# A two-layer decoder trunk: norms by token halves between the layers, and quarter-wise signals from the last scatter of the experts

**Trace summary.** One profiled execution on the slowest core, in us unless ns is written; L12 is line 12 of the kernel. 1 busy time (PEld: TensorE's weight loads), 2 busy tenths in 40 slices (PEclk: granted clock), 3 DMA queues, 4 the chain that ended last, 5 costly groups with the idle time before them and its releaser, 6 DMA issues.

```text
span 735.7 us, 10933 instructions
## 1 busy us (share of the span) xinstructions
PE 688.6 (94%) x4542; PEld 394.0 (54%) x4542; DVE 254.8 (35%) x709; ACT 166.4 (23%) x356; POOL 69.2 (9%) x56
## 2 busy tenths in 40 slices
PE   7999897989789999997999899999999989999996
PEld 4464454545533343334888689876654654333332
DVE  2127676424521122003344855433352532111101
ACT  2011534331102121112321542120121201221110
POOL 0001112000110000000000331110321011000000
PEclk9999999899989999999899999999999999999999
DMA  8979333003549999999106060060014649999971
GB/s 297 298 205 389 128 113 114 1 1 118 198 137 394 395 395 395 393 393 386 55 1 229 1 229 3 3 211 20 1 51 179 233 139 334 392 397 395 393 286 60
DMA packets 77026, 153.80 MB, mean 209 GB/s; under 512 B 13488, under 2 KB 15152, under 8 KB 76848
## 3 DMA queue, kind: packets, MB, share of 16 engines
q1 hardware_dynamic: 74096, 142.60, 53.7%
q0 software_dynamic: 2880, 10.49, 3.8%
HBM read 149.94 MB, written 3.15 MB: 208 GB/s over the span
## 4 chain that ended last, share of the span: by engine, by line
PE 75%; DMA 11%; DVE 6%; ACT 4%; issue 2%; SPq 1%; POOL 0%; DVEq 0%; ACTq 0%; POOLq 0%
PE bank L660 14%; PE bank L1068 11%; PE bank L1852 9%; DMA ring<-in_w_expert_in 7%; PE bank L683 6%; PE bank L645 6%; PE bank L1124 4%; PE bank L1190 4%; PE bank L1214 4%; PE bank L2017 4%; PE bank L637 2%; ACT work L1757 2%; DMA token_rows<-work 2%; DMA work<-token_rows,slot_token 1%; DMA ring<-in_w_in_even 1%
## 5 line engine op out<-in xcount | busy, mean ns | idle before, releaser
L660 PE MATMUL bank<-ring,work 128*64 128x512 f32 x512 | 114.9, 602 | 6.7 <-DMA ring<-in_w_expert_in 3.0
L1068 PE MATMUL bank<-hT,ring 128*128 128x256 f32 x384 | 90.7, 392 | 2.5 <-DVE work L1401 2.5
L660 PEld LDWEIGHTS bank<-ring,work 128*64 128x64 f32 x512 | 39.1, 139 | 80.3 <-issue 80.3
L1068 PEld LDWEIGHTS bank<-hT,ring 128*128 128x128 f32 x384 | 73.2, 195 | 14.2 <-DVE work L1401 3.4
L1852 PE MATMUL bank<-ring,hT 128*128 128x512 f32 (+1 forms) x192 | 78.6, 564 | 1.5 <-DMA ring<-in_w_in_even 1.5
L867 DVE TENSOR_TENSOR work<-work,bank 128x256 f32<-128x256 f32 x16 | 6.7, 422 | 201.7 <-ACT work L458 201.7
L683 PE MATMUL bank<-ring,work 128*64 128x512 f32 x256 | 58.5, 599 | 1.4 <-ACT work L460 1.4
L645 PE MATMUL bank<-work 128*128 128x512 f32 x128 | 57.8, 595 | 1.4 <-ACT work L464 1.4
L1852 PEld LDWEIGHTS bank<-ring,hT 128*128 128x128 f32 x192 | 35.7, 190 | 37.0 <-issue 35.3
L371 POOL TENSOR_TENSOR rstd<-rstd,const 128x1 f32<-128x1 f32 (+5 forms) x12 | 18.6, 1548 | 273.1 <-DVE rstd L361 265.2
L464 ACT ACTIVATE work<-bank 128x512 f32<-128x512 f32 x32 | 19.1, 597 | 88.0 <-PE bank L683 88.0
(11 more groups left out here) (310 smaller groups left out, 804.4 us busy)
## 6 DMA issues: line engine op xcount, KB each, us to landing
ring<-in_w_expert_in SPq DMA_DIRECT2D x32, 2048.0 KB, 18.8
ring<-in_w_expert_out SPq DMA_DIRECT2D x16, 2048.0 KB, 19.1
ring<-in_w_in_odd SPq DMA_DIRECT2D x8, 2048.0 KB, 19.6
ring<-in_w_in_even SPq DMA_DIRECT2D x5, 2048.0 KB, 10.5
ring<-in_w_out_even SPq DMA_DIRECT2D x2, 2048.0 KB, 15.9
ring<-in_w_out_odd SPq DMA_DIRECT2D x2, 2048.0 KB, 8.4
token_rows<-work POOLq DMA_DIRECT2D x4, 512.0 KB, 4.3
const<-in_tables SPq DMA_DIRECT2D x1, 1135.0 KB, 10.4
```

Of the source, the lines that this page charges most:

```text
L660: done = pe.matmul(bank[2][halves[e], :], picked[:, kt, halves[e]], by_k(slots[e])[:, kt, :], start=(kt == 0), stop=(kt == KT - 1))
L1068: last = pe.matmul(bank[b % 2][:, 0:T], by_k(n % SLOTS)[:, k, p * P:(p + 1) * P], hT[:, k, :], start=(k == 0), stop=(k == KT - 1))
```

**Old kernel.**

- median of three runs: 742.86 us (739.28 to 743.45)
- the profiled execution: 737.51 us, its span 735.7 us
- TensorE busy, share of the span: 94%
- VectorE, ScalarE, GpSimd: 35%, 23%, 9%
- chain that ended last: TensorE, DMA, VectorE, ScalarE: 75%, 11%, 6%, 4%
- mean granted TensorE clock: 0.981

**Computes.**

```python
def rms_norm(x, gain):
    y = x * lax.rsqrt(jnp.mean(x * x, axis=-1, keepdims=True) + 1e-6)
    return y * gain

def hierarchical_moe(h, ...):                       # h: 256 x 1024
    # top-1 group of 4, then top-2 experts of that group; gates: 256 x 16, two nonzero a row
    for grp in range(4):
        gu = jnp.einsum('nd,edf->nef', xt, w_ein[sl])
        act = jax.nn.silu(gu[..., :256]) * gu[..., 256:] * gates[:, sl, None]
        y = y + jnp.einsum('nef,efd->nd', act, w_eout[sl])
    return y

def reference(x, ...):
    for layer in range(2):
        h = rms_norm(x, norm_mix[layer])
        x = x + (even_mixer if layer == 0 else odd_mixer)(h, ...)   # each begins with h @ w_in
        h = rms_norm(x, norm_ffn[layer])
        x = x + hierarchical_moe(h, ...)
    return x
```

**Patch.** The last scatter now gives a signal for each quarter, inside its branch, token half by token half; the matmul of zeros behind the branches is gone (the crowded branch gets four such matmuls of its own). VectorE adds a quarter as soon as its signal is there, and the stores of the output follow in the same order. Squares, inverse roots, scaling and turning over go by token halves, and so do the copies into `hT` with the gains. The first projection of each mixer waits for one half of `hT` at a time. The matmuls of zeros ahead of the second layer's norm are 20, not 50.

```diff
-        WARM = {"mix norm": 50, "router": 20, "places": 4, "rows": 34}
+        WARM = {"mix norm": 20, "router": 20, "places": 4, "rows": 34}
...
# TensorE, the norm
             if l:
                 keep_warm(pe, WARM["mix norm"], 3 * l)
-            pe.wait_ge(S["scaled"], TT * (nth(l, "mix") + 1))
-            turn_in(pe, "turned", xn)
-            pe.wait_ge(S["hT_act"], 4 * (l + 1))
-            pe.wait_ge(S["hT_dve"], 4 * (nth(l, "mix") + 1))
+            for t in range(TT):
+                pe.wait_ge(S["scaled"], TT * nth(l, "mix") + t + 1)
+                for k in range(KT):
+                    last = pe.transpose(bank[2 * t + k // 4][:, (k % 4) * P:(k % 4 + 1) * P],
+                                        xn[:, t, k * P:(k + 1) * P], ident)
+                    if k % 4 == 3:
+                        last.then_inc(S["turned"], 1)
+
+        def normed_half(pe, l, t):
+
+            pe.wait_ge(S["hT_act"], TT * l + t + 1)
+            pe.wait_ge(S["hT_dve"], hT_dve_count(l, "mix") + t + 1)
...
# TensorE, end of the branch of the experts
                 pe.wait_ge(S["pair_out_ready"], (l + 1) * NE)
-                scatter(1)
+                for t in range(TT):
+                    for c in range(2):
+                        pe.matmul(bank[4 + 2 * c + t][:], turned_pair[:, 1, 2 + t, :],
+                                  pair_out[:, c * 512:(c + 1) * 512], start=False, stop=True,
+                                  skip_group_check=True).then_inc(S["experts_done"], 1)
...
             either(pe, l, routed_only, everything)
-            pe.matmul(bank[7][:, 256:512], zeros, finite, start=False, stop=True,
-                      skip_group_check=True).then_inc(S["experts_done"], 1)
...
# VectorE, the additions
-            eng.wait_ge(S["experts_done"], l + 1)
-            for c in range(2):
-                for t in range(TT):
+            for t in range(TT):
+                for c in range(2):
+                    eng.wait_ge(S["experts_done"], 4 * l + 2 * t + c + 1)
                     eng.tensor_tensor(x[:, t, c * 512:(c + 1) * 512], ...
...
# VectorE, the norm
-            inverse_root(eng, f"mix{l}", rstd[:, 0:TT], ss[:, 0:TT], 1.0 / D)
             for t in range(TT):
+                eng.wait_ge(S["squared"], squared_count(l, "mix") + t + 1)
+                root_argument(eng, rstd[:, t:t + 1], ss[:, t:t + 1], 1.0 / D)
+            for t in range(TT):
+                eng.wait_ge(S["root_ready"], ROOTS.index(f"mix{l}{t}") + 1)
                 eng.tensor_scalar(xn[:, t, :], x[:, t, :], rstd[:, t:t + 1], None, ALU.mult).then_inc(
                     S["scaled"], 1)
-            for k in (2, 3, 6, 7):
-                eng.wait_ge(S["turned"], 4 * nth(l, "mix") + k // 2 + 1)
-                eng.tensor_scalar(hT[:, k, :], bank[k // 2][:, (k % 2) * T:(k % 2 + 1) * T],
-                                  gainT[:, g0 + k:g0 + k + 1], None, ALU.mult).then_inc(S["hT_dve"], 1)
+            for t in range(TT):
+                eng.wait_ge(S["turned"], 4 * nth(l, "mix") + 2 * t + 2)
+                eng.tensor_tensor(hT[:, 4:8, t * P:(t + 1) * P], bank[2 * t + 1][:].rearrange("p (k t) -> p k t", k=4),
+                                  gain, ALU.mult).then_inc(S["hT_dve"], 1)
...
# ScalarE copies hT[:, 0:4] the same way, four copies of 128 columns for each half.
# First projection of layer 1
             for c in range(4):
+                if c % 2 == 0:
+                    normed_half(pe, 1, c // 2)
                 for k in range(KT):
```

More of the change, by code:

```diff
@@ L355, in build @@
         n_small = [0]
-        ROOTS = ["mix0", "heads12", "kc", "fox0", "fox1", "ffn00", "ffn01", "mix1", "o0", "o1", "ffn10", "ffn11"]
+        ROOTS = ["mix00", "mix01", "heads12", "kc", "fox0", "fox1", "ffn00", "ffn01", "mix10", "mix11", "o0", "o1", "ffn10", "ffn11"]
         def root_argument(eng, to, of, mean):
@@ L394, in nth, with hT_dve_count @@
             return 2 * l + (f == "ffn")
+        def hT_dve_count(l, f):
+            return 6 * l + (TT if f == "ffn" else 0)
         def squared_count(l, f):
@@ L400, in norm_act @@
         def norm_act(eng, l):
-            first = l == 0
-            if not first:
-                eng.wait_ge(S["x_added"], 2 * TT * nth(l, "mix"))
             for t in range(TT):
-                if first:
+                if l == 0:
                     eng.wait_ge(S[f"x_landed{t}"], 16)
+                else:
+                    eng.wait_ge(S["x_added"], 4 * TT * l - 2 * TT + 2 * (t + 1))
                 if t:
@@ L411, in norm_act @@
                                accum_out=ss[:, t:t + 1]).then_inc(S["squared"], 1)
-            g0 = l * KT
             eng.wait_ge(S["rows_turned_out"], 2)
-            for k in (0, 1, 4, 5):
-                eng.wait_ge(S["turned"], 4 * nth(l, "mix") + k // 2 + 1)
-                eng.activation(hT[:, k, :], bank[k // 2][:, (k % 2) * T:(k % 2 + 1) * T], ACT.Copy,
-                               scale=gainT[:, g0 + k:g0 + k + 1]).then_inc(S["hT_act"], 1)
+            eng.wait_ge(S["squared"], squared_count(l, "mix") + TT)
+            for t in range(TT):
+                eng.wait_ge(S["turned"], 4 * nth(l, "mix") + 2 * t + 1)
+                for k in range(4):
+                    last = eng.activation(hT[:, k, t * P:(t + 1) * P], bank[2 * t][:, k * P:(k + 1) * P], ACT.Copy,
+                                          scale=gainT[:, l * KT + k:l * KT + k + 1])
+                last.then_inc(S["hT_act"], 1)
         def norm_ffn_act(eng, l):
@@ L488, in warm @@
                 pe.matmul(bank[7][:, 0:256], tile[:, 0:P], tile, start=True, stop=True)
-        def turn_in(pe, name, src):
-            for g in range(4):
-                for i in range(2):
-                    for t in range(TT):
[L495 to L498, removed]
         def norm_pe(pe, l):
@@ L519, in router_logits @@
             def router_logits(t, k0, k1):
-                pe.wait_ge(S["hT_dve"], 4 * nth(l, "ffn") + 2 * t + k1 // 4)
+                pe.wait_ge(S["hT_dve"], hT_dve_count(l, "ffn") + 2 * t + k1 // 4)
                 for k in range(k0, k1):
@@ L626, in everything @@
                     outputs(i, MOE_STEP - 1, 1)
+                for t in range(TT):
+                    for c in range(2):
+                        pe.matmul(bank[4 + 2 * c + t][:, 256:512], zeros, finite, start=False, stop=True,
+                                  skip_group_check=True).then_inc(S["experts_done"], 1)
                 for name, n in (("rows_turned", NE), ("pair_turned", PAIRS)):
@@ L703, in moe_pe @@
             either(pe, l, routed_only, everything)
-            pe.matmul(bank[7][:, 256:512], zeros, finite, start=False, stop=True,
-                      skip_group_check=True).then_inc(S["experts_done"], 1)
         def norm_dve(eng, l):
-            eng.wait_ge(S["squared"], squared_count(l, "mix") + TT)
-            inverse_root(eng, f"mix{l}", rstd[:, 0:TT], ss[:, 0:TT], 1.0 / D)
             for t in range(TT):
+                eng.wait_ge(S["squared"], squared_count(l, "mix") + t + 1)
+                root_argument(eng, rstd[:, t:t + 1], ss[:, t:t + 1], 1.0 / D)
+            for t in range(TT):
+                eng.wait_ge(S["root_ready"], ROOTS.index(f"mix{l}{t}") + 1)
                 eng.tensor_scalar(xn[:, t, :], x[:, t, :], rstd[:, t:t + 1], None, ALU.mult).then_inc(
                     S["scaled"], 1)
-            g0 = l * KT
-            for k in (2, 3, 6, 7):
-                eng.wait_ge(S["turned"], 4 * nth(l, "mix") + k // 2 + 1)
-                eng.tensor_scalar(hT[:, k, :], bank[k // 2][:, (k % 2) * T:(k % 2 + 1) * T],
-                                  gainT[:, g0 + k:g0 + k + 1], None, ALU.mult).then_inc(S["hT_dve"], 1)
+            gain = gainT[:, l * KT + 4:l * KT + 8].unsqueeze(2).to_broadcast([P, 4, P])
+            for t in range(TT):
+                eng.wait_ge(S["turned"], 4 * nth(l, "mix") + 2 * t + 2)
+                eng.tensor_tensor(hT[:, 4:8, t * P:(t + 1) * P], bank[2 * t + 1][:].rearrange("p (k t) -> p k t", k=4),
+                                  gain, ALU.mult).then_inc(S["hT_dve"], 1)
         def join_and_route(eng, chain, l):
@@ L1689, in _ @@
             for m in range(2 * TT):
-                c, t = divmod(m, TT)
+                t, c = divmod(m, 2)
                 sp.wait_ge(S["x_added"], 2 * TT * (2 * LAYERS - 1) + m + 1)
@@ L1698, in _ @@
         def _(pool):
-            root_pool(pool, "mix0", rstd[:, 0:TT])
+            for t in range(TT):
+                root_pool(pool, f"mix0{t}", rstd[:, t:t + 1])
             root_pool(pool, "heads12", rstd[:, 0:TT * 12])
@@ L1712, in _ @@
             if LAYERS > 1:
-                root_pool(pool, "mix1", rstd[:, 0:TT])
+                for t in range(TT):
+                    root_pool(pool, f"mix1{t}", rstd[:, t:t + 1])
                 gdn_pool(pool)
@@ L1848, in project @@
                             pe.wait_ge(S["forget_landed"], 16)
+                    if c == 0:
+                        normed_half(pe, 0, t)
```

**Predicted.** One chain between the layers was taken as the bound: additions signalled only behind the branch, then norms. Savings of 4.8 us there and 2.4 us at the end make 7.2; 742.86 - 7.2 = 735.7 us, between 731.5 and 740.

**Outcome.** The kernel now needs 1.3% less time.

The changed kernel takes 730.2 us (median of four runs, 726.14 to 731.81). The kernel before, with a fourth run beside it, has a median of 741.07 us (733.49 to 743.45). The ratio is 0.9867, with a 95% interval of 0.9824 to 0.9909: some 10 us less, and between 6.7 and 13 (the two medians by themselves give 0.9853). Ratios and intervals leave out executions more than 1.5% slower than the fastest of their kernel (three of the ten runs of the changed kernel with 50 matmuls of zeros, one of the ten with the norms whole, one of the 30 of the kernel before), while the medians in us hold all runs. The profiled execution took 730.24 us, its span 728.4 us against 735.7.

What follows compares the result with a forecast made beforehand.

Steps and rivals of the forecast that it cites:

- where the bound was, and where it went: Between the layers: additions under the scatter, ending near 336.7 us; TensorE's leaving of the branch and 20 matmuls become the bound.
- 4.8 us to the first work of layer 1: Passage from layer 0's last scatter: layer 1 starts near 345.0 us in place of 349.8, 4.8 us sooner.
- The 20 matmuls, put at 3.7 us: Ahead of layer 1's norm: matmuls of zeros from near 339.0 to about 342.7 us, at a granted clock of 0.57.
- the clock only as a danger: TensorE at 1.2 GHz from 343 to 359 us gives 4.5 us back; with another 4 us instruction stop, 744 us.
- 2.4 us at the end: Kernel's end: three of four additions run under the scatter, the last begins with its end, 2.4 us sooner.
- the start, which I had put at nothing: Kernel's start: the first projection waited for weights, so nothing changes there.
- the two terms: Passage between the layers and kernel's end: 4.8 + 2.4 = 7.2 us saved.

Runs made afterwards that it cites:

- second comparison: The changed kernel itself, unaltered, timed again in more rounds against the kernel before: 727.16 us against 737.48, ratio 0.9858 (0.9800 to 0.9917).

**Why the prediction was off, and where it was right.**

**What happened.** The changed kernel is faster by 1.3% (interval 0.9% to 1.8%), and in a second comparison by 1.4%. The main cause is the passage from layer 0 to layer 1: from the end of the last scatter of the experts to the fourth projection block it took 32.40 us and takes 25.42, and 25.27 in a second trace. The 232 us behind it, up to the experts of layer 1, are as long as before.

| kernel (one trace each) | scatter's end to small products, us | to fourth block, us | products and three blocks over their full-rate time, us | granted clock, scatter's end to fourth block |
|---|---|---|---|---|
| before | 14.07 | 32.40 | 3.25 | 0.84 |
| before, 20 matmuls of zeros | 15.38 | 33.62 | 3.17 | 0.80 |
| quarter signals, 20, norms whole | 10.16 | 28.53 | 3.29 | 0.82 |
| changed, but 50 | 13.43 | 28.51 | 0 | 0.88 |
| changed, but signal behind the branch | 10.45 | 25.53 | 0 | 0.93 |
| changed | 8.61 | 25.42 | 1.74 | 0.87 |
| changed, second trace | 10.19 | 25.27 | 0 | 0.86 |

(The small products are the 128 matmuls of 8 columns at the start of layer 1's mixer; a block is 16 records of its first projection. Last column but one: the durations of the small products and of the first 48 block records, less 3.83 and 10.56 us, the shortest that the traces have.)

**Right: where the bound was, and where it went.** I said that the additions, signalled only behind the branch, and the norms bound the passage, that they would run under the scatter, and that TensorE's leaving of the branch with its 20 matmuls of zeros would be the new bound. The changed kernel's trace shows it: scaled data at 338.6 us, matmuls of zeros until 341.44, no gap after. Two bounds stood almost level before: the scaled data came 10.78 us after the scatter, the end of the matmuls of zeros 10.41. So moving one alone can't let turning over start sooner. With the matmuls cut to 20 and nothing else it started at 10.73 us, and the ratio was 1.0023; with everything changed but 50 matmuls kept it started at 11.60 us, and the ratio was 0.9954 (0.9906 to 1.0002). The trace of that kernel reached the fourth block 3.9 us sooner than before all the same, of which 3.25 lie in the small products and the blocks. Beside the cut to 20, the quarter signals or the halves of the norms alone each bring the small products from 15.38 us to 10.16 and 10.45. At the start of the kernel the first projection waited for weights before and after, as I said.

**Right in mechanism: 4.8 us to the first work of layer 1.** I had TensorE leave the branch 3.0 us after the scatter, then 20 matmuls of zeros, then turning over, 9.0 us in all; it was 8.4 in the first trace and 9.9 in the second (13.8 before). The 20 matmuls, put at 3.7 us, took 3.77 and 4.45.

**Wrong: the clock only as a danger.** I read that the projection blocks ran at a granted clock of 0.50 before, took that time as the same on both sides, and named the clock only as the strongest way to lose. It went the other way. The small products and the first three blocks were 3.2 to 3.3 us over their full-rate time in the three kernels that do the norms whole, and 0 to 1.7 us in the four traces of kernels with norms by halves. So the 4.8 us were mis-sized: to the fourth block the passage gives 7.0, which is 5.46 up to the small products and 1.52 in the small products and the three blocks, and in the second trace 3.88 and 3.25.

In other words I charged the half rate twice. Before, the slow matmuls of zeros ran beside the chain of additions and norms, and the 3.25 us in the products and blocks were all that the half rate cost. Now the matmuls of zeros are on the path. I put 20 of them at 3.7 us, an estimated 1.6 us over their full-rate time (33 took 3.42 us at a granted clock of 1.00, from 343 us on in the kernel before, so 20 take 2.1), and left the 3.25 us where they were: 4.85 us. The traces have 3.4 us in the first (1.7 in the matmuls of zeros and 1.74 behind them) and 3.2 in the second (2.4 in them, 0.8 in turning over, none behind). With 50 matmuls in the changed kernel nothing was slow behind them, but they took 8.54 us, an estimated 3.3 over the full rate.

The kernel with the quarter signals and 20 matmuls but the norms whole differs from the changed one by the halves alone, and its fourth block comes at 28.53 us. Over the whole passage the granted clock was 0.80 to 0.84 in the three kernels with whole norms, and 0.86 to 0.93 in the four traces with halves. That the halves keep the clock up because TensorE no longer waits between turning over and the first product (1.06 us before, none after) is argued and not shown: no run changed that wait alone, and the first trace of the changed kernel lost 1.74 us behind turning over without any such wait.

The Trainium skill ("TensorE: Matmul & The Clock Gate", Part 1, "What's actually happening") says that the half rate is the default which activity lifts, and that how many matmuls run slowly differs between executions of one kernel. The traces agree: the same 20 matmuls took 3.77 and 4.45 us, after the same stop of 3.0 to 3.1 us.

**Wrong: 2.4 us at the end.** The last addition ended 2.35 us sooner after the last scatter, as I had worked out, but the span did not follow. From that scatter's end to the span's end it took 5.77, 5.91 and 6.21 us in three kernels with the signal behind the branch, and 5.49, 5.38, 4.76 and 4.82 in four traces with quarter signals: about 0.85 us in the mean. I had taken it that the stores end as much sooner as the additions. The DMA view of the changed kernel's last 6 us (DMA share in tenths, and GB/s, in 40 slices of 0.15 us) shows what lies between:

```profile
DMA  9708999429998159997000000000000000000000
GB/s 423 287 14 355 410 410 423 151 109 382 396 369 341 41 232 492 382 369 273 0 0 0 0 14 0 14 14 14 27 27 27 14 27 27 14 0 0 0 0 0
...
q8 instruction: 1, 0.02, 1.2%
```

Nearly all of the stores are through at 725.3 us, 2.3 us after the scatter, but a trickle follows to 727.5, and the span ends 0.9 us after it. The same view from 725.3 us to the end says what trickles, and the view of 724.6 to 724.9 us where the fetch of instructions lies:

```profile
q1 hardware_dynamic: 20, 0.03, 3.6%
...
q8 instruction: 1, 0.02, 24.5%
```

The trickle is on the queue of the stores: their last 16 packets of 2 KB, one after another. The fetch begins among the stores, at 724.7 us, and its packet takes 1.2 us (24.5% of 16 engines' 0.3 us). The first packet of the trickle begins where it ends, at 725.9. In the kernel before, the fetch is ahead of the stores and nothing comes behind them:

```profile
GB/s 0 0 0 0 0 0 0 0 109 0 0 0 0 0 0 0 287 437 382 396 314 369 355 410 423 410 423 423 396 355 396 437 410 342 28 0 0 0 0 0
```

The other kernels with quarter signals have the fetch among the stores too, and a trickle of 1.5 to 2.3 us that begins where it ends; the others with the signal behind the branch have it ahead of them, and no trickle. In all seven traces the span ends 0.9 us after the last packet of the stores. Less the trickle, the four tails are 3.2 us each, 2.6 below the kernel before, so the forecast 2.4 us would have held but for this collision. That the fetch holds up one of the 16 DMA engines with its share of the stores is read from these times; the trace doesn't number the engines, and no run moved the fetch. Which engine fetches there the trace doesn't say.

**What is left, and the time.** 7.0 and 0.85 us make 7.9, a ratio of 0.989, which both intervals hold; the measured savings, 9.9 and 10.5 us by the ratios, lie 2 to 2.6 us beyond. Part may be the start, which I had put at nothing: the first projection began at 13.24, 13.56 and 13.48 us in the three kernels with whole norms and at 12.44, 13.21, 13.39 and 12.15 in the four traces with halves, 0.6 us sooner in the mean. In two of the first three its last wait was for the copies into `hT` and not for weights, as in the kernel before with 20 matmuls of zeros (timeline, 7 to 16 us):

```profile
13.56 2.81 PE L1852 MATMUL bank<-ring,hT 128*128 128x512 f32 x6 [1.01 <-DVE hT L717]
```

The clock of the other stages may be the rest. The mean granted clocks of the second comparison, worked out as (1 - 0.977) x 737.5 = 17.0 us and (1 - 0.9825) x 727.2 = 12.7 us of lost rate, differ by 4.2 us. The windows of the passage (each stretch times one less its granted clock) account for 1.7 of it: 5.1 us before, and 3.4 in either trace of the changed kernel. Over the 41 runs of the kernel before, a us of lost rate goes with 0.67 us of span (a fitted line), so the 2.5 us of it outside the passage would be worth an estimated 1.7 us. Whether they come from the change or from chance stays open. The predicted 735.7 us was also built on a before of 742.86 us, the median of three runs; a fourth run beside the changed kernel made it 741.07, and 30 runs on another chip gave 737.97. Of the 5.5 us between 735.7 and 730.2, 1.8 are this lower time of the kernel before, 0.7 are the two terms (7.9 for 7.2), and 3.0 are what is left between the medians. The measured 730.2 us lies below the range of 731.5 to 740. The forecast saving of 7.2 us by itself, 1.0%, lies inside the measured interval of 0.9% to 1.8%.

**What to carry to other kernels.**

Where filler matmuls run beside a chain, find both ends before touching either: here 10.41 and 10.78 us, and only shortening both together let the next stage start sooner. Read the granted clock of the stage behind the one that is changed, since a stretch at half rate may move, hide under a wait or go away, and do not count it both where it was and where it goes. And stores that start sooner end sooner only if nothing else is on their way: here a fetch of instructions that used to run ahead of them fell among them.

**What the runs showed that was not expected.**

- TensorE stops for 3.00 to 3.10 us when it leaves the experts' branch in layer 0, in all seven traces, and for only 0.28 to 0.60 us in layer 1, where a matmul behind the branch shows it. Neither the quarter signals nor the matmuls of zeros touch it, and it is now the only long piece of the passage in which TensorE does nothing. The Trainium skill ("Runtime: NRT & Kernel Launch", "Instruction fetch mechanics") says that a taken branch to instructions that are not at hand waits for a DMA fetch. The DMA views of both kernels have a packet of the instruction queue in that stretch, which agrees; no run here moved it.
- The place of the slow stretches shifts between executions of the same kernel, and its cost with it: 1.74 us in the blocks in one trace, none in them in the other, but 1.5 us more in the matmuls and the turning over. The sum to the fourth block hardly moved (25.42 and 25.27 us).
- With one signal behind the branch the kernel was as fast (0.9877) as with quarter signals (0.9867 and 0.9858), as far as these intervals can tell. By the traces the quarter signals still bring the small products 0.3 and 1.8 us sooner (10.19 and 8.61 us against 10.45).
